# Where block 2's U rows are gathered, and when the tokens of two blocks are placed

**Profiler page.** How to read it: one execution, slowest core, us unless ns; L and a number is a source line. 1 busy time by engine, 2 the same in 40 slices (tenths; PEclk the granted TensorE clock), 3 DMA queues, 4 the chain that set the end, 5 groups by cost and what they waited for, 6 DMA issues and landing times.

```text
span 2629.7 us, 29221 instructions
## 1 busy us (share of the span) xinstructions
PE 2319.6 (88%) x11802; PEld 1683.3 (64%) x11802; DVE 1470.6 (56%) x2342; ACT 376.0 (14%) x657; POOL 673.4 (26%) x470
## 2 busy tenths in 40 slices
PE   8999999988964698887697799899999999999980
PEld 8999999947621588777597799544444444444430
DVE  3333333254578978677564470355555555555578
ACT  3444333321000211000031040000000000000001
POOL 2000000000144624222101100233334444544452
PEclk9999999999987799999898999999999999999995
DMA  6444444365999899999958948999999999999994
GB/s 248 145 147 147 144 145 147 151 253 217 422 391 368 324 405 387 420 421 421 412 204 331 423 162 305 352 418 415 418 419 412 419 417 421 420 420 420 418 394 200
DMA packets 129924, 861.41 MB, mean 328 GB/s; under 512 B 14752, under 2 KB 14880, under 8 KB 33824
## 3 DMA queue, kind: packets, MB, share of 16 engines
q1 hardware_dynamic: 63360, 425.88, 41.2%
q0 software_dynamic: 56960, 408.97, 37.9%
q10 hardware_dynamic: 9504, 25.17, 2.5%
HBM read 833.75 MB, written 26.21 MB: 327 GB/s over the span
## 4 chain that ended last, share of the span: by engine, by line
DMA 44%; PE 32%; DVE 13%; issue 5%; POOL 4%; ACT 2%; DVEq 0%; ACTq 0%; SPq 0%; POOLq 0%
DMA scratch<-peer_v,idx_v 26%; DMA arena<-peer_u,idx_u 14%; PE bank L1243 8%; DVE scratch L1635 5%; PE bank L963 4%; PE bank L964 3%; PE bank L967 3%; DMA ln_rows<-u_tiles 3%; POOL arena L574 2%; PE bank L1085 2%; PE bank L1226 2%; PE bank L985 2%; PE bank L981 2%; PE bank L982 2%; DVE arena L1574 1%
## 5 line engine op out<-in xcount | busy, mean ns | idle before, releaser
L1574 DVE CUSTOM_DVE_ANT_0 arena<-arena,x 128x2048 f32<-128x2048 f32 x256 | 583.5, 2288 | 208.4 <-DMA arena<-peer_u,idx_u 207.9
L574 POOL DMA_INDIRECT arena<-peer_u,idx_u x256 | 329.2, 1286 | 630.2 <-DVE dots L1574 581.0
L1635 DVE SCALAR_TENSOR_TENSOR scratch<-scratch,gate 128x2048 f32<-128x2048 f32 x112 | 263.4, 2351 | 381.7 <-DMA scratch<-peer_v,idx_v 380.8
L589 POOL DMA_INDIRECT scratch<-peer_v,idx_v x112 | 271.4, 2423 | 466.6 <-DVE scratch L1635 454.9
L1243 PE MATMUL bank<-scratch,ln_rows 128*128 128x128 f32 x2048 | 244.2, 280 | 53.4 <-DMA ln_rows<-u_tiles 31.9
L1243 PE MATMUL bank<-scratch,cache 128*128 128x128 f32 x2048 | 242.0, 278 | 48.4 <-DMA cache<-u_tiles 48.4
L1243 PEld LDWEIGHTS bank<-scratch,ln_rows 128*128 128x128 f32 x2048 | 236.6, 195 | 59.4 <-DMA ln_rows<-u_tiles 37.4
L1243 PEld LDWEIGHTS bank<-scratch,cache 128*128 128x128 f32 x2048 | 234.3, 193 | 54.1 <-DMA cache<-u_tiles 54.1
L1286 DVE TENSOR_TENSOR arena_rounded<-arena,w_high 128x1024 fp32r<-128x1024 f32 x96 | 113.8, 1223 | 266.4 <-ACT w_high L656 266.3
L1263 PE MATMUL bank<-ln_rows,scratch 128*128 128x512 f32 x512 | 232.1, 596 | 7.8 <-DVE arena L1609 7.8
L1263 PE MATMUL bank<-ln_rows,arena 128*128 128x512 f32 x512 | 230.2, 592 | 0.0
(11 more groups left out here) (209 smaller groups left out, 2855.1 us busy)
## 6 DMA issues: line engine op xcount, KB each, us to landing
ln_rows<-u_tiles SPq DMA_DIRECT2D x64, 1024.0 KB
cache<-u_tiles SPq DMA_DIRECT2D x64, 1024.0 KB
ln_rows<-peer_v SPq DMA_DIRECT2D x64, 1024.0 KB
cache<-peer_v SPq DMA_DIRECT2D x64, 1024.0 KB
arena<-w_heads SPq DMA_DIRECT2D x32, 1024.0 KB, 5.1
arena<-w_out SPq DMA_DIRECT2D x24, 1024.0 KB, 8.3
arena<-w_heads SPq DMA_DIRECT2D x8, 2048.0 KB, 8.7
arena<-w_q SPq DMA_DIRECT2D x16, 1024.0 KB, 9.2
```

Of the source, the lines that this page charges most:

```text
L574: pool.indirect_dma_start(out=u_row[k % U_SLOTS], out_offset=None, in_=peer_u, in_offset=bass.IndirectOffsetOnAxis(ap=idx_u[:, p % 2, k:k ...
L589: pool.indirect_dma_start(out=v_row[slot], out_offset=None, in_=peer_v, in_offset=bass.IndirectOffsetOnAxis(ap=idx_v[:, q % 2, k:k + 1], a ...
L1574: dve.tensor_tensor_reduce(u_row[slot], u_row[slot], x1[:, 0 if p < H else 2, :], 1.0, 0.0, ALU.mult, ALU.add, dots[:, p % 2, k:k + 1]).th ...
L1635: dve.scalar_tensor_tensor(out=residual2, in0=v_row[slot], scalar=coef[:, GROUPS_DENSE + q, k:k + 1], in1=residual2, op0=ALU.mult, op1=ALU ...
```

**Starting point.**

| what | value |
|---|---|
| time, median of 3 | 2632.5 us |
| the profiled execution | 2631.36 us |
| its span | 2629.7 us |
| TensorE busy | 2319.6 us (88%) |
| VectorE busy | 1470.6 us (56%) |
| GpSimd busy | 673.4 us (26%) |
| mean DMA rate over the span | 328 GB/s |
| DMA share of the chain that ended last | 44% |

**Reference program.**

```python
def peer_block(xb, w_q, subkeys, u_tab, v_tab):
    ...
    eidx = jnp.take_along_axis(cidx, pos, axis=-1)
    g = jax.nn.softmax(top, axis=-1)
    u = u_tab[eidx]
    act = jax.nn.gelu(jnp.einsum('nd,nhkd->nhk', xb, u), approximate=False) * g
    return jnp.einsum('nhk,nhkd->nd', act, v_tab[eidx])
```

**Patch.**

`TOGETHER` is the first place whose gathers are issued beside V's tiles. It goes from 10 to 8, so places 8 and 9 move there. The choice (1, 3) no longer has a place's dot products in its gaps; the coefficients of place 7 are made right after it. The tokens of block 0 are placed from U's tile 56 on (was 64), those of block 1 from tile 78 on (was 92), and no dot products stand between them. The row additions of V begin 20 dot products after the first dot product of the V stage.

```diff
-TOGETHER = H + 2
+TOGETHER = H
 LAST_ADDS = 24
 V_ALONE = H * K - LAST_ADDS + V_SLOTS
 HOT_PER_TILE = 12
-HOT_AT = (64, 92)
+HOT_AT = (56, 78)
...
 def adds_after(i):
 
-    return (i - TOGETHER * K + 1) * (H * K - LAST_ADDS) // ((PLACES - TOGETHER) * K)
+    first = TOGETHER * K + K + 4
+    return max(i - first + 1, 0) * (H * K - LAST_ADDS) // (PLACES * K - first)
...
             for j, upto in enumerate((2, 6, 10, HOT_AT[0] // A_CHUNK)):
                 gate_numerators(1, j)
-                activate(5 + j)
+                if j < 3:
+                    activate(5 + j)
...
                         copy_picks(b)
                         if b:
-                            activate(TOGETHER - 1)
                             act.wait_ge(a_spilled, 32)
...
-                if k == 3 and p > 0:
+                if k == 3 and p > 0 and p != TOGETHER:
                     weigh(p - 1)
...
-            for j in range(4):
+            for j in range(3):
                 dots_and_choice(5 + j, 1, j)
+            choose(1, 3)
+            weigh(TOGETHER - 1)
             for n in range(P):
                 hot_token(0, n)
-            dots_of(TOGETHER - 1)
             for n in range(P):
                 hot_token(1, n)
```

**Predicted.** The prediction took TensorE to bound U's stage without gathers and the transfers to bound V's. U's -59 us and V's +81 us gave +22 us on 2632.5 us, forecast as 2653 us, range 2636 to 2672.

**Outcome.** Slower: a run takes 1.2% more time than it did.

| | before | after |
|---|---|---|
| time, median of 6 | 2635.93 us (2630.42 to 2637.47) | 2667.41 us (2663.72 to 2670.98) |
| ratio | | 1.0124, 95% interval 1.011 to 1.0137 |
| span of the profiled execution | 2629.7 us | 2669.9 us |
| TensorE busy | 2319.6 us | 2312.6 us |
| VectorE busy | 1470.6 us | 1472.3 us |

The change costs 31.5 us in the medians.

What follows compares the result with a forecast made beforehand.

Steps and rivals of the forecast that it cites:

- U's stage gets shorter by 59 us: U's stage from 1219 us: 84 tiles at TensorE's pace, placements and allowance take 389 us, ending near 1608 us.
- The 10 us allowed for the spill and the choice: In U's stage: 10 us for the spill of the first coefficients, meeting tiles at full pace, and the lone choice.
- the choice itself hides: In U's stage: the lone choice ends well before tile 56, so it adds no time of its own.
- V's stage gets longer by 81 us: V's stage has no free transfer time; 33.5 MB more at 414 GB/s make it 1002 us, 81 us more.
- TensorE's 881 us fit inside: V's stage: TensorE's 881 us of work fit in the lengthened 1002 us, so TensorE stops being a limit there.
- The change takes away the gathers that filled the gap: U's stage: placements leave the queues partly idle, 158 GB/s in the first; the gathers between them are taken away.
- The way to a faster kernel that I named: Spill and choice hide, U's stage 69 us less, V's 64 more, tail overlap 3 us: 2624 us; chance of faster 0.10.

**Why the direction was right and the size came out near the top of the range.**

**The main cause.** The change moves the work of two places (32 gathers and the dot products on them) out of U's stage, where the DMA queue had room, into V's, where it had hardly any, and starts V's row additions 20 dot products late. The kernel moves 861.41 MB either way, and the time follows how long the queue is not full. Against a full queue at 421 GB/s it is idle for 173 us after the change and for 134 us before, from 1219 us to the last row of V. 27 us of the difference are in U's stage: without 32 row gathers beside its tiles TensorE sets the pace there at 311 GB/s, and the 33.5 MB come back in V's stage, where the queue was already full (413 GB/s over 889 us before, 416 over 891 us after). With these gathers put back beside U's last tiles and the row additions of V started at once, and with the lone choice and the new placements kept, the kernel took 2629.51 us instead of 2667.41 us. The kernel before took 2635.93 us, so the parts that were kept gained about 6 us.

**That cause has two parts, of about 23 and 15 us, less the 6 us gained.** From 2629.51 us, moving one place's 16 gathers into V's stage gave 2644.36 us (+14.9), starting the row additions 20 dot products into that stage instead of 4 gave 2659.07 us (+14.7), and moving the other place's gathers gave the changed kernel's 2667.41 us (+8.3). The splitting holds for this order of steps (in the first of them the additions also begin 4 dot products into the stage instead of with it, and the kernel before took 2635.25 and 2634.27 us beside the two groups of runs); the late start was measured with one place moved, not with two. The 23 us are those of the moved places, bytes and dot products together. How much of them is the bytes is not shown. With the 32 gathers cut from 1 MB to 64 KB in both kernels, which leaves the dot products in their places, the change still cost 29.9 us (2592.91 to 2622.77 us). The loss then lay in V's stage alone, and U's was idle for 143 and 144 us. So the costs overlap: without most of the bytes, the rest of the change costs about as much.

**U's stage gets shorter by 59 us: nearly right.** I gave 389 us from 1219 us to its end, by 3.57 us a tile and 7.18 us with tokens, and it took 395. It ended 52 us earlier (1614 us instead of 1666), and 7 us of the loss that I had not forecast are here. After the second placement the trace has 39 tiles (1248 matmuls of 32 a tile) in 139.37 us, 3.57 us each, as foreseen:

```profile
1352.19 23.25 DMA ln_rows<-u_tiles
...
1474.73 139.37 PE bank L1244 x1248
```

The other row (both from the chain of waits of the changed kernel: start, us, what) is the wait for a tile behind the spill of block 0's coefficients, with TensorE at 39.13 of 50 us there. The 10 us allowed for the spill and the choice about cover that; another 4.4 us of idle TensorE lie between 1219 and 1250 us, where the queue still ran at 398 GB/s, and I had nothing for them. That the choice itself hides was right: VectorE had finished it at 1253 us and then waited 15.47 us for the tokens' picks, until the first one-hot tile at 1268.93 us.

**V's stage gets longer by 81 us: too small, and this is the term of the sum that was off most.** The sum was 415 MB at 414 GB/s, 1002 us, with the end left as it was. From U's end to the last row of V the changed kernel took 1018 us (1614 to 2632), against 926 before (1666 to 2592): 92 us more. While TensorE ran, the rate was 416 GB/s, a little above the 414 that I used. After its end it was 345 GB/s for 127 us; before, that stretch was 37 us at 372 GB/s. I had said that TensorE's 881 us fit inside, and had not asked what limits the rows once its tiles no longer fill the queue. The rate was lowest while rows of U and V still alternated:

```profile
2505.00:2565.00 60.00, 0.02 (x1) 0.00 (x0) 46.02 (x31) 0.91 (x2) 34.02 (x19) 0.53 0.85 311
```

VectorE in this stretch (start, us, what, idle before and what ended it):

```profile
2517.98 2.35 DVE L1636 SCALAR_TENSOR_TENSOR scratch<-scratch,gate 128x2048 f32<-128x2048 f32 x1 [1.10 <-DMA scratch<-peer_v,idx_v]
2520.25 2.28 DVE L1575 CUSTOM_DVE_ANT_0 arena<-arena,x 128x2048 f32<-128x2048 f32 x1
2524.70 2.35 DVE L1636 SCALAR_TENSOR_TENSOR scratch<-scratch,gate 128x2048 f32<-128x2048 f32 x1 [2.16 <-DMA scratch<-peer_v,idx_v]
2526.97 2.28 DVE L1575 CUSTOM_DVE_ANT_0 arena<-arena,x 128x2048 f32<-128x2048 f32 x1
```

A pair of rows, one of each table, takes 5.4 us on average (11 pairs from 2505.67 to 2564.60 us, 6.7 us in the pair shown), of which VectorE works 4.6 and waits for the row of V for the rest. With 40 instead of 24 rows left for the time after the last dot product, where six slots serve them, the queue was full for 70 us at 412 GB/s. But the kernel took 2664.27 us, only 3 us less, with 266 GB/s in the 25 us in which the slots changed over. What limits this stretch is thus read from the trace and not confirmed by a run.

**The late start of the additions was in the diff and not in my sum.** It was put at nothing, and it cost 14.7 us with one place moved. Only where the 32 gathers were cut to 64 KB did it show in the open: the queue fell to 304 GB/s for 110 us, and that kernel took 2622.77 us, 45 us less than with whole rows, where 31.5 MB are 75 us of a full queue. With whole rows the queue stays full at the start (416 GB/s from 1650 to 1700 us). There the late start made the stretch after TensorE's end 12 us longer; of the 13.8 us of idle queue that it added, 8.4 arose while TensorE still worked, at 413 against 417 GB/s, and 4.8 after. In the changed kernel the first row is added at 1731 us, 107 us after the stage's first dot product:

```profile
1623.75 2.28 DVE L1575 CUSTOM_DVE_ANT_0 arena<-arena,x 128x2048 f32<-128x2048 f32 x1
...
1730.47 0.69 DVE L1610 TENSOR_TENSOR arena<-arena,scratch 128x512 f32<-128x512 f32 x1 [5.15 <-DMA scratch<-s_kept]
1731.09 2.35 DVE L1636 SCALAR_TENSOR_TENSOR scratch<-scratch,gate 128x2048 f32<-128x2048 f32 x1
```

**"The change takes away the gathers that filled the gap": right in kind.** The kernel before with those gathers cut to 64 KB took 2592.91 us, so in U's stage the 31.5 MB cost 42 us of the 75 us that a full queue needs for them; the other 33 us were free there. The way to a faster kernel that I named (an overlap in the tail) went the other way: the tail is where most of the loss beyond my sum was.

**The number.** The two terms, -59 + 81, gave +22 us, and the medians moved by 31.5 us. The time of 2667.41 us is within the range of 2636 to 2672 but 14 us above the 2653 that I gave. The kernel before itself measured 3.4 us more in six runs than the 2632.5 us of three from which I counted, and the sum as written gives 2654.5, not 2653. The other 9.5 us are what the two stages lost beyond the sum; in the two profiled executions, which lie 40 us apart, it is 18 us, 7 in U's stage and 11 in V's. The late start had no term at all, so the direction was forecast with one of its costs missing.

**The limit itself.** The queue's 421 to 423 GB/s is this kernel's measured cap, on one core. The Trainium skill, "DMA: Bandwidth & Descriptors", section "Where 436 GB/s comes from", gives 435 GB/s as the ceiling of the fabric and about 358 GB/s as the HBM share of a core, of which it says that it binds for loads from HBM. The trace lies under the first and does not bear out the second: of the 861.41 MB, 833.75 MB are read from HBM, and V's stage holds 416 GB/s on average for 891 us. No run here has a second core loading beside this one.

**What stays open.** How the late start lowers the rate in V's stage by 4 GB/s, what it costs with both places moved, and how the 23 us divide between the moved bytes and the moved dot products were not separated.

**What to carry to other kernels.**

When one resource, here the DMA queue, is full in one stage and idle for part of another, moving bytes into the full stage costs up to their whole time, and taking them out of the other gives back only what they held up. Compare the two stages by the idle time of the queue, not by busy time. Put such bytes where the queue has room (here the 39 tiles at 311 GB/s). And when a stage gets more bytes than its compute covers, price the stretch after the compute ends by its own limits, slots and dependencies, not by the full rate; a consumer that starts late pays there too. Costs of this kind overlap: removing one limit, as with the small gathers, shows the next one and not a free stage.

**What the runs showed that I had not expected.**

- Taking 31.5 MB out of a stage with a full queue saved 45 us, not 75 us: where the bytes had been, the queue fell to 304 GB/s while 20 dot products had to pass before the first addition.
- The price of the same 32 gathers was almost equal in the two stages, 42 and 45 us, though the queue was idle in different places: U's stage in one kernel, the start and the end of V's in the other. The change without these bytes still cost 29.9 us.
- A gather of 1 MB by row indices takes 11 to 18 us on the chain of waits of the changed kernel while tiles share the queue, and 7 to 10 us once TensorE is done and two slots serve V. A slot is held for the gather and the addition behind it, so by an estimate from the rows at 2508.30 and 2517.98 us (9.59 and 2.36 us) two slots give a row about every 6 us.
- The lone choice and the two adjacent placements, with the gathers kept in U's stage behind them, made the kernel faster, ratio 0.9976 (0.9963 to 0.9989).
